# Lent weight slots for attention weights at the end of branch B, weight loads in four parts, w_out loads in sequence

### Which function is being tuned?

```python
u = rms_norm(h, norm_g[l])
z = u @ w_in[l]
aq, ak, av, ag, bq, bk, bv, bg, gm = jnp.split(z, offsets, axis=-1)
...
oa = diff_attention(aq, ak, av, lam, slopes)      # branch A, 8 heads, two softmax maps each
oa = rms_norm(oa, a_subln_g[l]) * (1.0 - lam_init)
oa = oa * silu(ag)
...
ob = gqa_attention(bq, bk, bv)                    # branch B, 8 heads, 2 key/value heads
ob = ob * silu(bg)
ya = oa @ w_proj_a[l]
yb = ob @ w_proj_b[l]
ga, gb = jnp.split(jax.nn.sigmoid(gm), N_BRANCHES, axis=-1)
h = h + (ga * ya + gb * yb) @ w_out[l]
return rms_norm(h, final_g)
```

### What was edited?

From tile 230 on a fifth buffer, and from tile 240 on a sixth, are available to branch B: the weight slots of `("qB", 6)` and `("gB", 6)`, once their projections are done. The list of buffers still loses numbers 3 and 4 at tiles 224 and 240. The slots of `("qB", 7)` and `("gB", 7)` take the first `ga` and `gb` loads; the first `yz` and the second `ga` load go into the lent slots after the transposes of their last tiles. Ring loads 4 to 53 are issued as four DMAs of a quarter of the columns each. Of the `w_out` quarters, the second is loaded as before, the third waits for it and for x tile 6, the fourth waits for the third, as does the load of the final gain.

```diff
--- before.py
+++ after.py
@@ -26,7 +26,8 @@
 NW = 4
 NX = 7
 LEAD = 7
-NPB = 5
+NPB = 7
+LENT = {5: (("qB", 6), ("yz", 0, 0)), 6: (("gB", 6), ("ga", 0, 1))}
 
 
 CHUNK = {"q": 0, "k": 8, "v": 16, "g": 24, "qB": 32, "kB": 40, "vB": 42, "gB": 44, "ga": 52, "gb": 68}
@@ -294,6 +295,7 @@
             b = T % 3
         else:
             have = [2, 0, 1] + ([3] if T < 128 + 96 else []) + ([4] if T < 128 + 112 else [])
+            have += [b for b in LENT if DONE_ROW[LENT[b][0] + (3,)] + 1 < 512 + 2 * (T - 128)]
             b = min(have, key=lambda j: (order.index(j) if j in order else -1, have.index(j)))
         if b in order:
             order.remove(b)
@@ -303,6 +305,7 @@
 
 
 PBUF, PB_BEFORE = tile_buffers()
+LAST_IN = {b: max(T for T in PBUF if PBUF[T] == b) for b in LENT}
 
 
 def stage0_order():
@@ -421,6 +424,14 @@
             i = min(range(NW), key=lambda j: (last.get(held[j], 2000 + n), j))
         else:
             i = min(range(NW), key=lambda j: WORDER.index(held[j]))
+        if k == ("ga", 0, 0):
+            i = slot[("qB", 7)]
+        elif k == ("gb", 0, 0):
+            i = slot[("gB", 7)]
+        elif k == ("yz", 0, 0):
+            i = slot[("qB", 6)]
+        elif k == ("ga", 0, 1):
+            i = slot[("gB", 6)]
         slot[k], before[k], held[i] = i, held.get(i), k
     return slot, before
 
@@ -510,7 +521,7 @@
     RK = KX[0][1].bitcast(F32)[:, 0:512]
     qT = QX[0]
     kT = [KX[0][0], VR[:, 8 * 2048:9 * 2048]]
-    PB = P1 + P2
+    PB = P1 + P2 + [WR[:, WSLOT[LENT[b][0]] * 2048:(WSLOT[LENT[b][0]] + 1) * 2048] for b in sorted(LENT)]
     oag = [VR[:, h * 2048:(h + 1) * 2048] for h in range(8)]
     obg = [KX[0][1], KX[1][0], KX[1][1], QX[1], KX[0][0], VB[:, 0:2048], P2[0], P2[1]]
 
@@ -813,6 +824,8 @@
                 dst, scale = (P2[T % 2] if m else PB[PBUF[T]]), 2.0 ** (-(T // 16 + 1))
             if m == 0 and half == 0 and PB_BEFORE[T] is not None:
                 act.wait_ge(*of("dt%d" % PBUF[T], PB_BEFORE[T]))
+            elif m == 0 and half == 0 and PBUF[T] in LENT:
+                act.wait_ge(*of("pj", LENT[PBUF[T]][0] + (3,)))
             elif m == 0 and half == 0 and T < 128:
                 act.wait_ge(*of("xt", (NB - 1, 1)))
             elif m == 0 and half == 0:
@@ -1205,13 +1218,20 @@
                     pool.wait_ge(*of("pj", ("z" if b[0] == "yz" else b[0], 32 * b[1] + 2 * b[2] + 1)))
                 else:
                     pool.wait_ge(*of("pj", (b[0], b[1], 3)))
+            for p in LENT:
+                if LENT[p][1] == key:
+                    pool.wait_ge(*of("dt%d" % p, LAST_IN[p]))
             if key[0] == "yz":
                 src = wp_d[key[2]]
             elif key[0] in ("ga", "gb"):
                 src = win_d[CHUNK[key[0]] + key[2]]
             else:
                 src = win_d[CHUNK[key[0]] + key[1]]
-            eng.dma_start(out=WR[:, slot * 2048:(slot + 1) * 2048], in_=src).then_inc(*up("dw%d" % slot, key, 16))
+            parts = 4 if NW <= i < N_RING + 2 else 1
+            n = 2048 // parts
+            for j in range(parts):
+                eng.dma_start(out=WR[:, slot * 2048 + j * n:slot * 2048 + (j + 1) * n], in_=src[:, j * n:(j + 1) * n]).then_inc(
+                    *up("dw%d" % slot, key if j == parts - 1 else (key, j), 16))
 
         def positions(dst, src, sem, key):
             for r0 in (0, 32):
@@ -1244,7 +1264,10 @@
                         "p (k c) -> p k c", k=4)).then_inc(*up("dwo0", q, 16))
         pool.wait_ge(*of("pj", ("z", 63)))
         eng.dma_start(out=VR[:, 0:8192], in_=wout_d[1]).then_inc(*up("dwo1", 0, 16))
+        pool.wait_ge(*of("dwo1", 0))
+        pool.wait_ge(*of("dx%d" % ((NX - 1) % NX), ("E", NX - 1)))
         eng.dma_start(out=VR[:, 8192:16384], in_=wout_d[2]).then_inc(*up("dwo2", 0, 16))
+        pool.wait_ge(*of("dwo2", 0))
         eng.dma_start(out=KXR, in_=wout_d[3]).then_inc(*up("dwo3", 0, 16))
 
 
@@ -1292,6 +1315,7 @@
         for ts in range(4, NX):
             x_tile(ts)
         sp.wait_ge(*of("mg", 63))
+        sp.wait_ge(*of("dwo2", 0))
         eng.dma_start(out=FG, in_=fg_d[:, :]).then_inc(*up("dfg", 0, 16))
         for ts in range(NB):
             rows_ = slice(ts * 128, (ts + 1) * 128)
```

### What does the profiler show before the change?

The page is one execution under the profiler, slowest core; times in us unless marked ns, Lnnn a source line. Parts: engine busy times, 40 slices in busy tenths (PEclk is TensorE's granted clock), DMA queues, the critical chain, the costliest instruction groups (busy, mean ns, idle before and its releaser), DMA issues.

```text
span 2347.6 us, 36369 instructions; the slowest of 8 cores (2317.8 to 2347.6 us)
## 1 busy us (share of the span) xinstructions
PE 2241.8 (95%) x11952; PEld 1138.3 (48%) x11952; DVE 1228.1 (52%) x2150; ACT 1226.5 (52%) x2380; POOL 100.3 (4%) x178
## 2 busy tenths in 40 slices
PE   4899999999999999999998879999999999998998
PEld 2455555555555545554554444444444444443443
DVE  4677777777777788666765553122122122121433
ACT  5687878878788888677786764111111111111322
POOL 3000000000000000000000000000000100000000
PEclk9999999999999999999998999999999999999999
DMA  8666677576775657897899997444444644448372
GB/s 247 151 108 107 107 119 115 95 124 104 113 113 104 113 100 132 155 159 134 143 165 135 144 135 118 72 73 80 81 81 72 109 73 79 81 89 207 100 238 111
DMA packets 585046, 280.84 MB, mean 120 GB/s; under 512 B 558064, under 2 KB 558448, under 8 KB 578208
## 3 DMA queue, kind: packets, MB, share of 16 engines
q1 hardware_dynamic: 562016, 192.19, 42.6%
q0 software_dynamic: 22848, 86.32, 23.4%
HBM read 208.54 MB, written 16.78 MB: 96 GB/s over the span
## 4 chain that ended last, share of the span: by engine, by line
PE 81%; DMA 7%; DVE 5%; issue 4%; ACT 2%; DVEq 0%; ACTq 0%; SPq 0%
PE psB L591 24%; PE psB L722 9%; PE psA L722 9%; PE psA L652 8%; PE psB L624 8%; PE psA L740 5%; PE psB L740 5%; PE psA L771 4%; PE psA L674 4%; PE psB L771 4%; DMA wt<-p 3%; DMA p<-x 2%; ACT p L824 1%; DMA wt<-x 1%; DVE psB L1102 1%
## 5 line engine op out<-in xcount | busy, mean ns | idle before, releaser
L591 PE MATMUL psB<-u,wr 128*128 128x512 bf16 x3328 | 842.5, 381 | 11.1 <-DVE qx L1108 8.4
L824 ACT ACTIVATE p<-psA 128x1024 bf16<-128x1024 f32 x512 | 525.0, 1026 | 156.1 <-PE psA L652 96.4
L591 PEld LDWEIGHTS psB<-u,wr 128*128 128x128 bf16 x3328 | 320.7, 98 | 364.8 <-issue 23.0
L824 ACT ACTIVATE p<-psA,ssq 128x1024 bf16<-128x1024 f32 x256 | 285.7, 1116 | 145.9 <-PE psA L674 117.1
L652 PE MATMUL psA<-kx,qx 96*128 96x512 bf16 (+7 forms) x1216 | 313.3, 345 | 1.6 <-DVE kx L969 1.6
L722 PE MATMUL psB<-u,wr 128*128 128x512 bf16 x1024 | 228.1, 381 | 2.6 <-DVE p L1066 2.6
L722 PE MATMUL psA<-u,wr 128*128 128x512 bf16 x1024 | 226.4, 379 | 0.0
L652 PEld LDWEIGHTS psA<-kx,qx 96*128 96x128 bf16 (+1 forms) x1216 | 117.0, 98 | 108.0 <-issue 2.1
L1018 DVE TENSOR_TENSOR p<-p 128x2048 bf16<-128x2048 bf16 x128 | 156.9, 1225 | 13.3
L722 PEld LDWEIGHTS psB<-u,wr 128*128 128x128 bf16 x1024 | 100.6, 98 | 124.5 <-issue 5.0
L722 PEld LDWEIGHTS psA<-u,wr 128*128 128x128 bf16 x1024 | 100.2, 98 | 120.6
(11 more groups left out here) (190 smaller groups left out, 2554.8 us busy)
## 6 DMA issues: line engine op xcount, KB each, us to landing
wr<-w_in POOLq DMA_DIRECT2D x116, 512.0 KB, 6.0
wt<-x SPq DMA_DIRECT2D x16, 1024.0 KB, 7.4
wr<-w_proj POOLq DMA_DIRECT2D x32, 512.0 KB, 5.8
u<-x SPq DMA_DIRECT2D x10, 1024.0 KB, 6.7
out<-u SPq DMA_DIRECT2D x9, 1024.0 KB, 8.6
wt<-p SPq DMA_TRANSPOSE x256, 4.4
wr<-x SPq DMA_DIRECT2D x4, 1024.0 KB, 29.0
vr<-w_out POOLq DMA_DIRECT2D x2, 2048.0 KB, 28.5
```

What stands on the lines that cost most here:

```text
L591: r = eng.matmul(PS[BANK[x]][:, :], lhsT=w[:, kc, :], rhs=u_tokens(kc, x[2] * BS, BS), start=(kc == 0), stop=(kc == KC - 1))
L824: eng.activation(out=dst[:, half * 1024:(half + 1) * 1024], in_=pair(i), func=AF.Exp, scale=scale, accum_out=asum(T, m, half)).then_inc(*u ...
```

### What were the times without the change?

| | before |
|---|---|
| median of 3 executions | 2344.97 us (2343.19 to 2403.05) |
| profiled execution, slowest core's span | 2349.14 us, 2347.6 us |
| spans of the cores | 2317.8 to 2347.6 us |
| granted TensorE clock, by core | 0.989 to 0.995 |
| TensorE busy | 2241.8 us, 95% |
| VectorE, ScalarE busy | 52%, 52% |
| DMA queues: hardware, software | 42.6%, 23.4% of 16 engines |

### Did it help?

The edit saved 1.3% of the run time.

| | before | after |
|---|---|---|
| median of 4 executions | 2344.08 us | 2311.87 us (2309.35 to 2316.67) |
| ratio of after to before | | 0.9869, 95% interval 0.9847 to 0.9892 |
| slowest core's span in the profiled execution | 2347.6 us | 2315.1 us |
| spans of the cores | 2317.8 to 2347.6 us | 2296.9 to 2315.1 us |
| granted TensorE clock, by core | 0.989 to 0.995 | 0.995 to 0.998 |

The kernel is 1.3% faster, 32 us.

A forecast was written before the change was run, and what follows sets the result against it. The prediction saw time lost to buffers awaiting DMA transposes at branch B's end and to x tile 4 landing late beside w_out loads; 2345 - 11 - 11 = 2323 us, range 2305 to 2343.

The forecast's parts named there:

- the loads in four parts I count at zero, plus or minus 5: Weight loads issued as four DMAs each: counted as no gain or loss, plus or minus 5 us.
- the warning of the slower case: Branch B: smaller pieces make weight loads dearer, transposes slip, 30 us outweigh both gains, 2353 us; slower by over 2%: chance 0.02.
- two lent slots keep five buffers to the end ... I count 11 us back: End of branch B: lent slots keep five exponential-tile buffers and the first yz load leaves the stretch; 11 us gained.
- the DMA share stays at 0.96 to 0.99: End of branch B: the DMA engines stay nearly full, at 0.96 to 0.99, which limits the buffers' gain to 11 us.
- so deeper buffers can only smooth bursts: End of branch B: with DMA nearly full, more buffers only smooth bursts; 11 us back, somewhat less than core 5 loses.
- The postponed loads: Loads put off at the end of branch B: needed tens of microseconds later, so they should cost nothing.
- The output stage: x tile 4 lands late beside three w_out loads; loading w_out one by one gains 11 us, later loads still in time.
- The sum: Whole kernel: 2345 us less 11 at the end of branch B and 11 in the output stage gives 2323 us.

### Why was the prediction right in its range and wrong about the source?

**The main cause.** The kernel became 32 us faster (2344.1 to 2311.9 us, ratio 0.9869). Some 12 us of it come from the output stage, where the loads of `w_out` no longer delay an x tile: with nothing but these loads in sequence the slowest of cores 0 to 3 went from 2344.2 to 2331.5 us. Some 20 us, what this leaves of the 32, come from branch B, where the weight loads of GpSimd's queue collide less with the DMA transposes of the attention weights. Three parts of the change do that, and they overlap. Four DMAs for each weight load, put in alone, took the slowest of cores 0 to 3 to 2325.5 us; the gain was on the odd-numbered cores alone, and the longest time for which one transpose held SyncE's queue on core 3 went from 10.9 to 5.2 us. The later gate loads alone (the new slot order, with no buffer lent) took it to 2333.0 us, and the lent buffers with that order to 2330.9 us. None of them is the only source: the whole change with each load in one DMA still came to 0.9886 of before.

**The size.** Forecast were 2323 us, 22 us of gain; 2311.9 is inside the range of 2305 to 2343, and the gain was half as large again. The chances were right to stay within 2%.

**The step that failed: "the loads in four parts I count at zero, plus or minus 5".** Alone they gave 18.7 us, the largest of the parts. The forecast looked at total DMA work, which the split indeed leaves as it is (median landing of a transpose 4.6 us either way, 280.84 and 280.86 MB moved in all). It didn't ask how long one load keeps transposes from being served. The signs were in the trace of before: transposes with a median hold of 2.0 us had a longest of 10.9 us, 3.4 us after a load's issue, and odd cores ran rows 640 to 704 (of score rows; branch B is 512 to 767) in 118 to 126 us with all five buffers, where even ones needed 113.6. For the same reason the warning of the slower case, small pieces that cost 30 us, was wrong in sign. As a term of the sum, on top of all the rest, the split is worth about 4 us by the two ratios (0.9869 with it, 0.9886 without) and 7.5 us by the slowest of cores 0 to 3 (2309.3 and 2316.8 us), on different chips and so not settled. As far as that lies near the 5 us allowed, it is luck and not the reason given: cores 1 and 3 still gain 11 to 12 us by the split there, but the slowest core of the profiled execution is then one that waits for the last transposes.

**The end of branch B: "two lent slots keep five buffers to the end ... I count 11 us back".** The change does gain there, and more: the stretch from row 704 to the last went from 118 to 131 us down to 106 on cores 0 to 3. The loss had been read in one stretch of 50 us, 14 us on core 5; against the changed kernel core 5 lost 12 us before row 704 and 26 behind it. With each load in one DMA the whole change gained some 27 us, of which the `w_out` loads make up about 13, so slots and order together gave some 14 us where 11 were forecast (an estimate from these ratios). The cause given was too narrow as well. With the new slot order alone, so with later gate loads and no buffer lent, the slowest of cores 0 to 3 gained 11.2 us (2344.2 to 2333.0); the whole change without the buffers came to 0.9877 of before, the whole change to 0.9869, on different chips, which is no difference that these runs can tell. The buffers make the stretch from row 704 shorter by 5 to 7 us, but the slowest core does not clearly end earlier for it. That "the DMA share stays at 0.96 to 0.99", "so deeper buffers can only smooth bursts", held, but the bursts were the loss.

**The postponed loads "should cost nothing": missed.** They were not late for the gates, but now go out beside the last transposes of branch B. On the slowest core of the changed kernel one transpose took 20.15 us, TensorE stood for over 10 us, and the stage from the first gate took 679.1 instead of 668.0 us. With the order alone the transpose at that place already took 12.7 to 15.7 us to land instead of 9.1 to 9.8, but the stage still took 668.0 to 670.6 us on cores 0 to 3. Without the lent buffers, but with this order and the loads in parts, two of four cores took 677.4 and 675.9 us; with the order and the buffers, but whole loads, two took 675.9 and 675.8 us. So the order makes the last transposes late, and as far as these runs show, that costs up to 11 us on some cores once something else has made the end of branch B faster. Why some cores are hit and others are not stays open.

**The output stage: right, in cause and size.** Forecast 11 us; 12.7 us with this part alone. x tile 4 landed after 24 to 27 us instead of 47 to 53 us on cores 0 to 3, and the later `w_out` quarters came in time but for 1.5 us on one of these cores.

**The sum.** Measured alone, the loads in parts (18.7), the `w_out` loads (12.7) and the slot order (11.2) come to 42.6 us, and the whole gives 32. The first and third overlap: each takes away part of the same collisions of loads and transposes at the end of branch B. The `w_out` part lies in another stage, which is shorter by 8.5 to 15 us in the whole change too.

### What carries over to other kernels?

When two kinds of transfers share DMA engines that are near full, look at the longest landing beside the median, and at what was issued just before it; a hold of 11 us shows in no busy share (around them the DMA share was 1.00 to 1.07 on core 3, and 0.98 to 1.05 on core 0, which had none of them). A bulk load that nobody waits for can be issued in several DMAs so that short, awaited transfers are held up less, even where the bytes stay the same. And put loads off only to a place where nothing awaited is in flight: an order that frees one stretch can collide with the transfers at its end.

### What was not expected of the hardware?

- Even and odd cores of a die differ under this mix of weight loads and transposes: with the same program, cores 0 and 2 took 2318.9 and 2321.8 us, cores 1 and 3 2339.7 and 2342.0 us. With loads in four parts all four took 2320 to 2323 us.
- From row 640 to 704 a transpose beside a load of 512 KB held its queue for up to 10.1 to 11.1 us on the four odd cores and for up to 5.5 to 6.8 us on the even ones. With the loads cut in four DMAs, by columns or by partitions, the longest hold was 4.7 to 5.3 us on cores 1 and 3. What in the hardware makes odd cores slower was not tried, nor parts issued at another pace.
- Where TensorE stood still for 10 us, waiting for a transpose (1410 to 1420 us, core 3, kernel after), the granted clock was 0.74 in that stretch and 0.75 in the next, a mean of its two levels of 1.2 and 2.4 GHz; the first 16 matmuls of 256 columns after it took 3.57 us instead of 1.75.
